# Softmax attention with scores formed keys on partitions, 512 queries at a time, the minima as a 65th contraction row

### Which function is being tuned?

```python
def gqa_block(q_blk, k, v):
    s = jnp.einsum('bkgqd,bksd->bkgqs', q_blk, k).astype(jnp.float32) * (HEAD_DIM ** -0.5)
    p = jax.nn.softmax(s, axis=-1)
    return jnp.einsum('bkgqs,bksd->bkgqd', p.astype(v.dtype), v)
...
        a_out = attention_branch(q, k, v, q_norm_g[i], k_norm_g[i], cos, sin, n_tok) * jax.nn.silu(a_gate)
        mixed = jnp.concatenate([f_out, a_out], axis=-1)
        h = h + jnp.einsum('ble,ed->bld', mixed, w_out[i])
```

### What was edited?

A block is now one head and 512 queries, 16 blocks in all. For each 128 queries (every fourth token of the block) `score_rows` forms the scores from the high parts only, queries on partitions, and VectorE takes their minimum (`minimum`), two blocks ahead. A DMA lays the four columns of minima as one row under the low part's partner, the high part of the queries (`block_minima`); the matching row of the keys' operand holds -1. `score_columns` forms the scores with the keys on partitions, 128 keys by 512 queries at a time, with a contraction over 64 rows of high and low query parts and then over 65 rows, the last of which subtracts the minimum. ScalarE takes the exponential of two such banks at a time into an SBUF tile (`exponentials`), GpSimd copies it to the high part (`probs_hi`, `meta_hi`) and VectorE forms the low part from the two SBUF tiles (`probs_lo`, `meta_lo`). The value product runs over 512 queries into one PSUM bank. The transposes and their evacuation are gone. Gating runs on 64 by 512 elements, and the loads of the gate come from SyncE's queue. Low parts of the keys are kept once rather than twice.

```diff
+            def block_queries(b):
+                h, cols = b // 2, slice(FW * (b % 2), FW * (b % 2) + FW)
+                if b < 2:
+                    sp.wait_ge(S["pr_done"], TT)
+                else:
+                    sp.wait_ge(S["sc_t"], SLOTS * (b - 1))
+                sp.dma_start(plain(QB[0:DH, b % 2, :]), plain(QS[0:DH, h, cols])).then_inc(S[f"qb_in{b % 2}"], 16)
+
+
+            def block_minima(b):
+                sp.wait_ge(S["sc_max"], 4 * b + 4)
+                sp.dma_start(plain(QB[DH:DH + 1, b % 2, :]).rearrange("o (p t) -> o p t", t=4),
+                             plain(NM[:, b % (AHEAD + 1), :])).then_inc(S[f"qb_in{b % 2}"], 16)
...
+            def probs_hi(b, j):
+                p = 4 * b + j
+                if p == 0:
+                    pool.wait_ge(S["w_used"], C_OUT)
+                if p >= 4:
+                    pool.wait_ge(S["av_mm"], SLOTS * (b - 1) + j + 1)
+                pool.wait_ge(S["sc_exp"], SLOTS * b + j + 1)
+                pool.tensor_scalar(PT[:, 0, p % 4, :], PX[:, p % 2, :], 1.0, 0.0, ALU.mult, ALU.add).then_inc(S["pt_hi"], 1)
+
+
+            def meta_hi(b):
+                if b >= 2:
+                    pool.wait_ge(S["av_mm"], SLOTS * (b - 1))
+                pool.wait_ge(S["sc_exp"], SLOTS * b + SLOTS)
+                pool.tensor_scalar(PTM[b % 2][0:META, :], PM[:, :], 1.0, 0.0, ALU.mult, ALU.add).then_inc(S["pt_hi"], 1)
+                pool.wait_ge(S["pt_hi"], 6 * b + 5)
+                pool.tensor_scalar(PTM[b % 2][META_VLO:META_VLO + META, :], PM[:, :], 1.0, 0.0,
+                                   ALU.mult, ALU.add).then_inc(S["pt_hi"], 1)
+                pool.wait_ge(S["pt_hi"], 6 * b + 6)
...
+            for b in range(BLOCKS):
+                for j in range(4):
+                    probs_hi(b, j)
+                    if b and j % 2:
+                        pool.wait_ge(S["pt_hi"], 6 * b + j + 1)
+                    if b and j == 1:
+                        gated(b - 1)
+                    elif b and j == 3:
+                        gated_lo(b - 1)
+                meta_hi(b)
...
-            def scores(i, parts=range(3)):
-                h, t = divmod(i, TT)
-                for b in parts:
-                    if i:
-                        pe.wait_ge(S["sc_exp"], 3 * i - 2 + b)
-                    for x, k2 in enumerate((KHH, KLL)):
-                        ins = pe.matmul(PB[:, b, 0:KPART], QS[:, h, P * t:P * t + P],
-                                        k2[:, h // GROUP, KPART * b:KPART * (b + 1)], start=x == 0, stop=x == 1)
-                    if b:
-                        ins.then_inc(S["sc_half" if b == 1 else "sc_mm"], 1)
-
-
-            def turn_probs(i, groups=range(3)):
-                for g in groups:
-                    pe.wait_ge(S["sc_exp"], 3 * i + (3 if g else 2))
-                    if i:
-                        pe.wait_ge(S["pt_lo"], 3 * (i - 1) + g + 1)
-                    for kt in range(4 * g, min(4 * g + 4, KTILES)):
-                        first, rows = tokens_of(kt)
-                        ins = pe.transpose(PB[0:rows, 3 + g, P * (kt % 4):P * (kt % 4) + P],
-                                           PR[:, i % 2, first:first + rows], IDENT[:, :])
-                    ins.then_inc(S["pt_mm"], 1)
-
-
-            def attend(p, part):
-                g = p // 4 // GROUP
-                if part == 0:
-                    pe.wait_ge(S["pt_lo"], 6 * (p + 1) - 1)
-                    if p >= 2:
-                        pe.wait_ge(S["o_bank"], p - 1)
-                dst = PB[:, 6 + p % 2, 0:PAIR]
-                if part and p == 0:
-                    pe.wait_ge(S["vv_meta"], 1)
-                if part:
-                    pe.wait_ge(S["pt_lo"], 6 * (p + 1))
-                    pe.wait_ge(S["pt_meta"], 2 * p + 2)
-                for kt in (range(4), range(4, TT))[part]:
-                    ph, pl = (PT[:, x, kt, PAIR * (p % 2):PAIR * (p % 2) + PAIR] for x in range(2))
+
+
+            def score_rows(i):
+                b = i // 4
+                first = FW * (b % 2) + i % 4
+                if i == 0:
+                    pe.wait_ge(S["kdup"], 1)
+                    pe.wait_ge(S["pr_done"], TT)
+                else:
+                    pe.wait_ge(S["sc_max"], i)
+                for part in range(3):
+                    ins = pe.matmul(PB[:, part, 0:KPART], QS[:, b // 2, first:first + FW - 3:4],
+                                    KHH[:, b // 8, KPART * part:KPART * (part + 1)], start=True, stop=True)
+                ins.then_inc(S["sc_mm"], 1)
+
+
+            def score_columns(b, j):
+                s = SLOTS * b + j
+                if s >= 2:
+                    pe.wait_ge(S["sc_exp"], s - 1)
+                if j == 0:
+                    pe.wait_ge(S[f"qb_in{b % 2}"], 32 * (b // 2 + 1))
+                for x, kt in enumerate((2 * j, 2 * j + 1) if j < 4 else (TT,)):
+                    first, rows = tokens_of(kt)
+                    dst = PB[0:rows, 4 + 2 * (s % 2) + x, :]
+                    pe.matmul(dst, KHH[:, b // 8, first:first + rows], QS[:, b // 2, FW * (b % 2):FW * (b % 2) + FW],
+                              start=True, stop=False)
+                    ins = pe.matmul(dst, KLB[0:DH + 1, b // 8, first:first + rows], QB[0:DH + 1, b % 2, :],
+                                    start=False, stop=True)
+                ins.then_inc(S["sc_t"], 1)
+
+
+            def attend(b, j):
+                dst, g, p = PB[:, 3, :], b // 8, 4 * b + j
+                if j == 4:
+                    pe.wait_ge(S["pt_hi"], 6 * b + 6)
+                    pe.wait_ge(S["pt_lo"], SLOTS * b + SLOTS)
+                    pe.matmul(dst, VV[0:META_ROWS, TT, g, 0:P], PTM[b % 2][0:META_ROWS, :],
+                              start=False, stop=True).then_inc(S["av_mm"], 1)
+                    return
+                if j == 0 and b:
+                    pe.wait_ge(S["o_bank"], b)
+                pe.wait_ge(S["pt_lo"], SLOTS * b + j + 1)
+                for kt in (2 * j, 2 * j + 1):
+                    ph, pl = (PT[:, x, p % 4, FW * (kt % 2):FW * (kt % 2) + FW] for x in range(2))
                     pe.matmul(dst, VV[:, kt, g, 0:P], ph, start=kt == 0, stop=False)
                     pe.matmul(dst[0:DH, :], VV[:, kt, g, P:P + DH], ph, start=False, stop=False)
-                    pe.matmul(dst, VV[:, kt, g, 0:P], pl, start=False, stop=False)
-                if part:
-                    pe.matmul(dst, VV[0:META_ROWS, TT, g, 0:P], PTM[0:META_ROWS, PAIR * (p % 2):PAIR * (p % 2) + PAIR],
-                              start=False, stop=True).then_inc(S["av_mm"], 1)
-
-            pe.wait_ge(S["kdup"], 2)
-            pe.wait_ge(S["pr_done"], TT)
-            scores(0)
+                    ins = pe.matmul(dst, VV[:, kt, g, 0:P], pl, start=False, stop=False)
+                ins.then_inc(S["av_mm"], 1)
...
+            for b in range(BLOCKS):
+                for j in range(SLOTS):
+                    behind = divmod(SLOTS * b + j - 2, SLOTS)
+                    if b and j == 1:
+                        attend(*behind)
+                    if b or j:
+                        score_columns(b, j)
+                    i = 4 * (b + AHEAD) + j
+                    if j < 4 and 8 < i < TILES:
+                        score_rows(i)
+                    if behind[0] >= 0 and (b == 0 or j != 1):
+                        attend(*behind)
+            attend(BLOCKS - 1, 3)
+            attend(BLOCKS - 1, 4)
...
+            def exponentials(b, j):
+                s, p = SLOTS * b + j, 4 * b + j
+                src = PB[:, 4 + 2 * (s % 2):6 + 2 * (s % 2), :].rearrange("p k n -> p (k n)")
+                act.wait_ge(S["sc_t"], s + 1)
+                if j == 4:
+                    if b:
+                        act.wait_ge(S["pt_hi"], 6 * b)
+                        act.wait_ge(S["pt_lo"], SLOTS * b)
+                    act.activation(PM[:, :], src[0:META, 0:FW], ACT.Exp, scale=-1.0).then_inc(S["sc_exp"], 1)
+                    return
                 if p >= 2:
-                    act.wait_ge(S["o_bank"], p - 1)
-                rc = RC[:, PAIR * (p % 2):PAIR * (p % 2) + PAIR]
-                link(act.activation(rc, PB[DH:P, 6 + p % 2, 0:PAIR], ACT.Ln))
-                act.activation(rc, rc, ACT.Exp, scale=-1.0).then_inc(S["o_inv"], 1)
-
-
-            def attended_hi(p):
-                row, col, buf = pair_place(p)
-                act.wait_ge(S["o_out"], p + 1)
-                act.activation(MIXA[row, 0, p // 8, col], OT[row, buf, :], ACT.Copy).then_inc(S["o_hi"], 1)
-                if p % 2 and p // 2 + 2 < 2 * HEADS:
-                    load_a_gate(p // 2 + 2)
-
-            for i in range(HEADS * TT):
-                if i == 1:
-                    a_gate_half(0)
-                if i == 2:
-                    act.wait_ge(S["w_used"], C_OUT)
-                    act.wait_ge(S["pt_zero"], 1)
-                    probs_hi(0)
-                if i == 5:
```

(213 more changed lines are left out.)

112 lines of the change are left out of this document (32 added, 80 removed).

### What does the profiler show before the change?

The page is one execution under the profiler, slowest core; times in us unless marked ns, Lnnn a source line. Parts: engine busy times, 40 slices in busy tenths (PEclk is TensorE's granted clock), DMA queues, the critical chain, the costliest instruction groups (busy, mean ns, idle before and its releaser), DMA issues.

```text
span 981.5 us, 16165 instructions; the slowest of 8 cores (977.4 to 981.5 us)
## 1 busy us (share of the span) xinstructions
PE 948.3 (97%) x6230; PEld 840.2 (86%) x6230; DVE 574.3 (59%) x1120; ACT 472.4 (48%) x1018; POOL 233.7 (24%) x298
## 2 busy tenths in 40 slices
PE   6899999999999999999999999999999999999997
PEld 6899997888879999999987877888787877899996
DVE  5446485377548999999972148611553441166665
ACT  6324352122248999999980035423334332255444
POOL 3208423206322323222231506132100000010001
PEclk9899999999999999999999999999999999999999
DMA  8113102302211000200003334522212448999950
GB/s 272 49 49 109 65 12 78 110 18 65 85 65 55 12 13 7 97 12 12 12 7 108 107 119 152 183 75 100 87 59 71 129 131 276 323 340 345 318 199 22
DMA packets 28466, 106.66 MB, mean 109 GB/s; under 512 B 4503, under 2 KB 4915, under 8 KB 24551
## 3 DMA queue, kind: packets, MB, share of 16 engines
q1 hardware_dynamic: 19751, 82.35, 25.4%
q10 hardware_dynamic: 8464, 22.75, 6.8%
q0 software_dynamic: 176, 0.54, 0.2%
HBM read 96.71 MB, written 8.91 MB: 108 GB/s over the span
## 4 chain that ended last, share of the span: by engine, by line
PE 78%; DVE 9%; ACT 5%; issue 4%; SPq 1%; DMA 1%; POOL 1%; ACTq 1%; POOLq 0%; DVEq 0%
PE psum L677 11%; PE psum L678 11%; PE psum L679 11%; PE psum L1220 8%; PE psum L943 6%; PE psum L956 6%; PE psum L1074 5%; PE psum L975 3%; PE psum L976 3%; PE psum L977 3%; PE psum L1176 1%; PE psum L1208 1%; DVE softplus_part L2234 1%; PE psum L1132 1%; DMA w_staging<-weights_split 1%
## 5 line engine op out<-in xcount | busy, mean ns | idle before, releaser
L956 PE MATMUL psum<-ident,probs 128*128 128x128 f32 (+1 forms) x576 | 93.8, 272 | 2.2 <-DVE probs_t_meta L2111 1.2
L677 PE MATMUL psum<-u,w_ring 128*128 128x260 f32 (+1 forms) x256 | 89.9, 351 | 4.5 <-POOL w_ring L544 4.5
L544 POOL TENSOR_TENSOR w_ring<-w_staging,w_ring 128x1024 fp32r<-128x1024 f32 (+1 forms) x38 | 93.5, 2459 | 3.2
L1585 ACT ACTIVATE probs<-psum,minus_max 128x348 f32<-128x348 f32 x192 | 92.0, 558 | 2.0 <-DVE minus_max L2135 1.6
L678 PE MATMUL psum<-u,w_ring 128*128 128x260 f32 (+1 forms) x256 | 88.1, 344 | 0.0
L679 PE MATMUL psum<-u,w_ring 128*128 128x260 f32 (+1 forms) x256 | 87.8, 343 | 0.0
L1220 PEld LDWEIGHTS psum<-x_times_gain,own_w 128*128 128x128 f32 x704 | 83.4, 194 | 5.1 <-issue 3.5
L2115 DVE TENSOR_TENSOR probs_t<-psum,probs_t 128x512 fp32r<-128x512 f32 x128 | 82.4, 686 | 8.9 <-ACT probs_t L1549 6.9
L1220 PE MATMUL psum<-x_times_gain,own_w 128*128 128x130 f32 x704 | 83.9, 278 | 3.4 <-ACT x_times_gain L1773 3.4
L1549 ACT ACTIVATE probs_t<-psum 128x512 fp32r<-128x512 f32 x128 | 72.9, 597 | 20.3 <-PE psum L956 13.0
L541 POOL TENSOR_TENSOR w_ring<-w_staging,zero 128x8 fp32r<-128x8 f32 x38 | 11.6, 306 | 289.0 <-PE psum L679 209.5
(11 more groups left out here) (309 smaller groups left out, 2358.3 us busy)
## 6 DMA issues: line engine op xcount, KB each, us to landing
own_w<-weights_up SPq DMA_DIRECT2D x22, 1024.0 KB, 11.5
w_staging<-weights_split SPq DMA_DIRECT2D x33, 512.0 KB, 3.4
own_w<-weights_in SPq DMA_DIRECT2D x32, 512.0 KB, 4.0
own_w<-in_w_down SPq DMA_DIRECT2D x11, 1024.0 KB, 9.4
x_again<-in_x ACTq DMA_DIRECT2D x16, 256.0 KB, 2.9
scratch_x<-h ACTq DMA_DIRECT2D x8, 512.0 KB, 3.0
own_w<-weights_br SPq DMA_DIRECT2D x4, 1024.0 KB, 12.9
own_w<-weights_out SPq DMA_DIRECT2D x4, 1024.0 KB, 11.4
```

Of the source, the lines that this page charges most:

```text
L544: pool.tensor_tensor(lo[:, 0:width], WS[:, s, 0:width], plain(hi[:, 0:width]), ALU.subtract).then_inc(S["w_split"], 1)
L677: pe.matmul(dst, sh, mh, start=first, stop=False)
L956: ins = pe.transpose(PB[0:rows, 3 + g, P * (kt % 4):P * (kt % 4) + P], PR[:, i % 2, first:first + rows], IDENT[:, :])
L1585: act.activation(PR[:, i % 2, KPART * b:KPART * (b + 1)], PB[:, b, 0:KPART], ACT.Exp, bias=NB[:, i % 2:i % 2 + 1], scale=-1.0).then_inc(S[ ...
```

### What were the times without the change?

| | before |
|---|---|
| time of the kernel | 984.28 us |
| span of the profiled execution | 981.5 us |
| TensorE busy | 948.3 us (97%) |
| VectorE busy | 574.3 us (59%) |
| ScalarE busy | 472.4 us (48%) |
| GpSimd busy | 233.7 us (24%) |
| in 400 to 500 us of the span: TensorE, VectorE, ScalarE, GpSimd busy | 100.00, 93.51, 93.15, 29.51 us |
| chain that ended last, TensorE's share | 78% |

### What happened to the run time?

Change in run time: +2.1%.

The changed kernel takes 1004.45 us (median of four, 1004.16 to 1006.53), against 984.07 us for the kernel before on the same chip. The ratio is 1.0209, with a 95% interval of 1.0196 to 1.0222: slower by 20.4 us. On the chips of the experiments further down many executions were granted a lower clock on some cores (0.90 and 0.91 between 700 and 960 us in two traces), so those kernels are compared by the time of one block and by the spans of the cores whose mean granted clock was 0.975 or more.

The account below looks back on a forecast made before the run. The prediction took GpSimd and VectorE in turns as the bound: 7.7 + 5.6 = 13.3 us a block, 14.3 us with waits, 229 us against 221 us before. That 8 us more gave 991 us, range 954 to 1007 us.

Parts of the forecast that it names:

- The mechanism it named: Attention blocks: GpSimd's 7.7 us and VectorE's 5.6 us do not overlap but run in turns, 13.3 us a block.
- the sign: Whole kernel: forecast slower, by 8 us over the blocks; chances slower 0.59, faster 0.36, within 0.2% 0.05.
- 1.1 us for the meta copies: GpSimd in each block: a guessed 1.1 us for the meta copies, part of its 7.7 us.
- TensorE's work falls: Attention stage: transposes gone, TensorE alone needs 12.2 us a block instead of 13.8 us, 26 us less for all.
- The twelve row scores: TensorE in each block: 12 matmuls of 348 columns, priced at 1.9 us.
- GpSimd and VectorE take turns on two SBUF operands: Attention blocks: GpSimd's work and VectorE's low part with both operands in SBUF do not overlap, so their times add.
- The rival: Attention blocks: GpSimd's plain copies do not hold VectorE up, TensorE's 12.2 us sets the pace, 958 us; faster had 0.36.
- The turns would take 13.3 us for 512 queries: Each block: GpSimd's 7.7 us plus VectorE's 5.6 us, taken in turns, make 13.3 us.
- With waits of the fixed order I expect 14.3 us a block: Each block: waits of the fixed order lift 13.3 us of turns to 14.3 us, 229 us for all blocks.
- gating and meta copies priced too low: GpSimd in each block: two gating operations at 1.2 us each and meta copies at a guessed 1.1 us.
- the old steps at 3.45 us: Attention before: TensorE's matmuls for a head's 128 queries take 3.45 us, four steps 13.8 us, 221 us in all.
- The forecast's own sum: Whole kernel: blocks at 229 us against 221 us, 8 us more than before, given as 991 us.

### Why was the prediction right in direction and wrong in size?

The prediction was 991 us, 7 us more than before. Measured were 1004.5 us, 20.4 us more, inside the range of 954 to 1007 us but with nearly three times the loss. The mechanism it named is the one that the runs show. The size is wrong, and the sign hung on a small margin: 14.3 us against 13.8 us for 512 queries, of which 1.0 us of waits and 1.1 us for the meta copies were guesses.

The main cause of the slowdown: the change took the split of the probabilities away from PSUM and ScalarE and gave it to GpSimd and to a VectorE subtraction with both operands in SBUF, and those two take turns. Reading one of the two operands from PSUM, at the same size, brought the time for 512 queries from 14.53 to 13.26 us. Sixteen times 1.27 us is 20 us, as much as the whole slowdown. Without the turns the changed form would have been a small gain over the 13.67 us of before. Moving GpSimd's four large copies to ScalarE brought the time from 14.81 to 13.76 us. The 14.53 us belong to a kernel that differs from the changed one in its pass for the minima, two matmuls of 512 columns instead of three of 348.

Point by point:

- TensorE's work falls. Forecast were 12.2 us for 512 queries against 13.8 us. It holds. A 512-column matmul starts 0.23 us after the one before it, where I had 0.24 us, so 43 of them are 9.9 us. The twelve row scores cost more than 1.9 us: three take about 0.63 us (from 271.89 us to the next matmul at 272.52 us), 2.5 us for twelve. Their weights are read with a stride and load in 0.31 us instead of 0.19 us. Together 12.4 us. What was saved on TensorE came back as waits and as matmuls at half the clock.
- GpSimd and VectorE take turns on two SBUF operands. It holds, for plain copies too: a 16x512 copy took 1.11 us beside such a subtraction and 0.61 us when that subtraction read from PSUM. In the other direction, a subtraction of VectorE that began 0.06 us after a plain 128x1024 copy of GpSimd took 2.04 us instead of 1.22 us. The rival, in which copies do not hold VectorE up and the kernel takes 958 us, falls with this. The Trainium skill, SBUF — State Buffer, section "Who interferes with whom", states that a VectorE instruction with two SBUF inputs contends with a GpSimd instruction that reads SBUF, that the ports the two engines share are an exclusive lock, that issue order decides who blocks, and that a VectorE instruction with at most one SBUF input, outside the two-port modes, does not contend. By that rule the trace agrees: whichever began second took longer, by 0.5 us and by 0.8 us in the two cases just named, and with one input in PSUM GpSimd's product fell from 1.90 to 1.29 us.
- The turns would take 13.3 us for 512 queries. Slightly low: by the lone durations GpSimd needs 4 x 1.05 + 1.29 + 1.33 + 2 x 0.61 = 8.0 us and VectorE 4 x 1.22 + 0.68 = 5.6 us, 13.6 us. With the minima left out the kernel still took 13.97 us, close above this sum.
- The step that failed is "With waits of the fixed order I expect 14.3 us a block". A block is 512 queries of one head. It took 14.81 us, 8 us more than forecast over sixteen blocks: 0.3 us for gating and meta copies priced too low, and 0.2 us because 1.2 us lie above the turns where the forecast had 1.0 us. The eight cores took 14.61 to 14.85 us, so the 0.2 us is no more than the spread between them. Waits for minima are among the 1.2 us: TensorE waited 18.3 us for them between 300 and 520 us. Once the turns are gone, leaving out the minima and their row scores still saves 1.43 us, waits and TensorE's own work together.
- The sum took the old steps at 3.45 us, 13.8 us for 512 queries. They ran at 13.67 us, which adds 2 us to the loss. The forecast's own sum, 8 us on 984 us, is 992 us and not 991 us, which is 1 us more of the miss.
- The sum counted only blocks. At the hand-over to the output projection TensorE waits 2.0 us for the low part of mixed_f (0.7 us before) and soon after runs six matmuls at 0.43 us apiece; that end is 1.9 us longer. The low part is late for two reasons. ScalarE's copy starts 1.5 us after the first output matmul instead of 0.3 us, behind the inversion of the row sums. VectorE's first subtraction takes 2.23 us instead of 1.23 us beside GpSimd's gating product.
- The clock was not in the sum at all. The mean granted clock of the slowest core went from 0.994 to 0.982. Filling one wait for each 512 queries with matmuls whose result nobody reads won 2 to 5 us. That is the least that the clock costs. It is part of the 1.2 us above and no further term.

Together the sixteen times 512 queries account for 237.0 - 218.7 = 18.3 us and the end for 1.9 us, of 20.4 us.

### What carries over to other kernels?

Before work is moved to GpSimd, look at what VectorE does beside it: while VectorE subtracts or multiplies two SBUF tiles and GpSimd reads SBUF, add the two engines' times instead of taking the longer one. An operand left in PSUM frees both. When two engines take turns, that sum is close to a floor, and taking other work off VectorE hardly helps: removing 5 us of minima for 512 queries saved 0.56 us of 14.53 us. A fixed order across five engines needs its waits priced too, here 1.2 us on 13.6 us. When a forecast is the small difference of two large sums, say how far each guess in them would have to be off to turn it round.

### What did the runs show of the hardware?

- Weights read with a stride of four elements loaded in 0.31 us, against 0.19 us for the other 128x128 loads, and three such matmuls of 348 columns took 0.63 us, where three of the kernel before took 0.48 us.
- After a pause of 1.24 us TensorE's matmuls of 512 columns ran 0.43 us apart from 403.6 to 406.2 us at a granted clock of 0.50, half of the full clock of 2.4 GHz, and then 0.23 us apart again. A pause did not always bring this: after one of 2.23 us, at 526.1 us, the granted clock stayed at 1.00 and the matmuls ran 0.23 us apart.
- Both engines lose in the turns, and the one that begins second loses: with the minima left out, VectorE's subtraction averaged 1.67 us and GpSimd's gating product 2.33 us, where alone they took 1.22 and 1.29 us.
